# Eight of a layer's input projections move out of the recurrence's steps into retention and grouped attention

**Trace summary.** The page is one execution under the profiler, slowest core; times in us unless marked ns, Lnnn a source line. Parts: engine busy times, 40 slices in busy tenths (PEclk is TensorE's granted clock), DMA queues, the critical chain, the costliest instruction groups (busy, mean ns, idle before and its releaser), DMA issues. The chain is left out here.

```text
span 2145.4 us, 28579 instructions
## 1 busy us (share of the span) xinstructions
PE 1679.6 (78%) x9586; PEld 912.6 (43%) x9586; DVE 540.3 (25%) x1341; ACT 401.3 (19%) x694; POOL 197.0 (9%) x249
## 2 busy tenths in 40 slices
PE   4899997889957877777775589977867977777784
PEld 3345554434444433333332545553544433333332
DVE  2244544235441100100010322453532110010012
ACT  1331132233131110101101221132321110110111
POOL 0023310000001000000001001210001000000001
PEclk9899998589968999999998599985878999999996
DMA  6921125364147999999995321120057999999992
GB/s 261 322 98 76 40 80 208 144 256 176 59 176 299 404 410 411 404 411 405 411 407 234 137 79 61 58 79 0 1 216 283 410 420 419 416 408 412 416 419 112
DMA packets 87676, 538.40 MB, mean 251 GB/s; under 512 B 13352, under 2 KB 14632, under 8 KB 27584
## 3 DMA queue, kind: packets, MB, share of 16 engines
q1 hardware_dynamic: 71616, 496.65, 57.1%
q0 software_dynamic: 9008, 28.35, 4.0%
q10 hardware_dynamic: 6992, 12.62, 1.5%
HBM read 511.33 MB, written 26.25 MB: 251 GB/s over the span
## 5 line engine op out<-in xcount | busy, mean ns | idle before, releaser
L574 PE MATMUL bank<-ring,featT 128*64 128x256 f32 (+1 forms) x2560 | 368.5, 434 | 101.7 <-DMA ring<-in_w_expert 72.7
L574 PE MATMUL bank<-featT 128*64 128x512 f32 (+5 forms) x1248 | 258.9, 509 | 52.2 <-DVE featT L1857 23.6
L574 PEld LDWEIGHTS bank<-ring,featT 128*64 128x64 f32 x2560 | 175.3, 139 | 283.9 <-DMA ring<-in_w_expert 129.9
L574 PE MATMUL bank<-hT,ring 128*128 128x512 f32 (+1 forms) x672 | 263.5, 549 | 19.5 <-ACT hT L976 18.6
L1852 DVE TENSOR_TENSOR featT<-featT,bank 128x256 f32<-128x256 f32 x64 | 26.9, 421 | 863.2 <-PE bank L574 863.2
L574 PEld LDWEIGHTS bank<-hT,ring 128*128 128x128 f32 x672 | 129.2, 196 | 138.9 <-issue 121.8
L574 PEld LDWEIGHTS bank<-featT 128*64 128x64 f32 (+2 forms) x1248 | 102.0, 151 | 177.8 <-issue 88.0
L574 PE MATMUL bank<-mats,sq 128*128 128x1 f32 (+1 forms) x376 | 72.2, 323 | 58.6 <-SPq L506 28.0
L574 PE MATMUL bank<-ring,hT 128*128 128x512 f32 (+1 forms) x256 | 101.1, 550 | 0.0
L574 PEld LDWEIGHTS bank<-mats,sq 128*128 128x128 f32 x376 | 70.4, 289 | 67.6 <-SPq L506 28.0
L574 PE MATMUL bank<-scratch,featT 128*64 128x256 f32 x512 | 65.0, 398 | 38.5 <-DMA scratch<-in_w_expert 37.5
(11 more groups left out here) (225 smaller groups left out, 1692.8 us busy)
## 6 DMA issues: line engine op xcount, KB each, us to landing
ring<-in_w_expert SPq DMA_DIRECT2D x192, 1024.0 KB, 28.1
featT<-in_w_expert SPq DMA_DIRECT2D x96, 1024.0 KB, 28.6
ring<-in_w_mod SPq DMA_DIRECT2D x48, 1024.0 KB, 6.9
vtok<-in_w_expert SPq DMA_DIRECT2D x32, 1024.0 KB, 27.4
Wst<-in_w_expert SPq DMA_DIRECT2D x32, 1024.0 KB, 28.2
scratch<-in_w_expert SPq DMA_DIRECT2D x32, 1024.0 KB, 28.4
ring<-in_w_in SPq DMA_DIRECT2D x28, 1024.0 KB, 6.9
y_rows<-zeros POOLq DMA_DIRECT2D x1, 12288.0 KB, 48.9
```

What stands on the lines that cost most here:

```text
L574: return pe.matmul(out, lhsT, rhs, start=start, stop=stop, skip_group_check=True, **kw)
```

**Timings so far.**

- median of 3 runs: 2148.24 us (2145.38 to 2150.49)
- profiled execution: 2147.13 us, span 2145.4 us, granted clock 0.9
- PE busy: 1679.6 us (78%)
- DVE busy: 540.3 us (25%)
- ACT busy: 401.3 us (19%)
- POOL busy: 197.0 us (9%)
- recurrence, layer 0 / layer 1: about 131 to 312 us / 1290 to 1429 us of the span
- retention and grouped attention, layer 0 / 1: about 312 to 463 us / 1429 to 1513 us

**Computes.**

```python
mod = jnp.dot(jax.nn.silu(c), w_mod) + b_mod            # 6 parts per layer, and the same for c_ctx
h = modulate(rms_norm(x, norm1_g), sh1, sc1)
p = split_columns(jnp.dot(h, w_in))                     # hc, pc likewise for the context
o_ret, oc_ret = retention_mixer(p[0:4], ...)            # readout: rms_norm(o) * silu(g)
o_gqa, oc_gqa = gqa_mixer(p[4:7], ...)
o_hg, oc_hg = hgrn2_mixer(p[7:12], ...)                 # the recurrence; readout: rms_norm(o) * silu(g)
o_df, oc_df = diff_mixer(p[12:15], ...)
x = x + g1 * jnp.dot(jnp.concatenate([o_ret, o_gqa, o_hg, o_df], axis=-1), w_out)
...
y = routed_moe(jnp.concatenate([h2, h2c], axis=0), ...) # top-2 of 32 experts
x = x + g2 * y
```

**Patch.** The order of the projections and the columns of `w_in` change, so that the gates `HG`, `RG` and the queries and keys `DQ`, `DK` of differential attention come last. These eight go to the four slots of retention and to early slots of `gqa`. In layer 0 modulation units take slots of the recurrence (7), `gqa` (8) and `df` (5). The order in which SyncE loads units is now derived from the slots. Retention waits for the rotation of seven tiles only; the last four rotations have a scratch of their own, as the first one overlaps with `prob`. Two readout norms of `gqa`'s slots come closer together.

```diff
--- before.py
+++ after.py
@@ -52,11 +52,6 @@
 
 
 MOD_LATER = [(0, u) for u in range(MOD_FIRST, 12)] + [(1, u) for u in range(12)]
-DENSE = [
-    [("mod", 0, u) for u in range(MOD_FIRST)] + [("in", 0, i) for i in range(7)] + [("mod", *lu) for lu in MOD_LATER]
-    + [("out", 0, i) for i in range(2)],
-    [("in", 1, i) for i in range(7)] + [("out", 1, i) for i in range(2)],
-]
 LEVELS = [0, 1, 2, 4, 8, 16, 32, 64]
 TINY = 2.0 ** -63
 
@@ -80,7 +75,6 @@
     qk_arg=18, qk_exp=18, dec=16, dec_free=8, mix_read=1, x_mixed=1,
     mask=1, idx=1, table=1, scores=1, scores_T=1, y_all=1,
     x_done=1, one_hots=1, normed=6)
-assert all(2 * len(d) % RING == 0 for d in DENSE)
 
 
 def max_blocks(n_tokens):
@@ -110,14 +104,14 @@
     [("feat", HQ), ("feat", HQ + 1), ("feat", ZF), ("feat", ZF + 1)],
     [("feat", ZB), ("feat", ZB + 1), ("feat", GQ), ("feat", GQ + 1)],
     [("v", 1, t) for t in range(4)],
-    [("feat", GK), ("feat", DQ), ("feat", DQ + 1), ("feat", DK)],
-    [("feat", DK + 1), ("feat", RQ), ("feat", RQ + 1), ("feat", RK)],
+    [("feat", GK), ("feat", RQ), ("feat", RQ + 1), ("feat", RK)],
     [("feat", RK + 1)] + [("v", 0, t) for t in range(4)],
-    [("feat", RG), ("feat", RG + 1), ("feat", HG), ("feat", HG + 1)]]
+    [("feat", HG), ("feat", HG + 1), ("feat", RG), ("feat", RG + 1)],
+    [("feat", DQ), ("feat", DQ + 1), ("feat", DK), ("feat", DK + 1)]]
 PROJECTED = [item for chunk in CHUNKS for item in chunk]
 PROJ_FIRST, PROJ_LEAD, PROJ_BESIDE = PROJECTED[:6], PROJECTED[6:8], PROJECTED[8:]
 FEAT_AT = {item[1]: n for n, item in enumerate(x for x in PROJECTED if x[0] == "feat")}
-ROPED = [GQ, GQ + 1, GK, DQ, DQ + 1, DK, DK + 1, RQ, RQ + 1, RK, RK + 1]
+ROPED = [GQ, GQ + 1, GK, RQ, RQ + 1, RK, RK + 1, DQ, DQ + 1, DK, DK + 1]
 
 
 def chunk_of(item):
@@ -144,26 +138,52 @@
 
     df = df_slot(L)
     slots = [[] for _ in range(2 * df - GQA_SLOT)]
-    for k, item in enumerate(PROJ_BESIDE):
-        slots[k * LEVEL_STEPS // len(PROJ_BESIDE)].append(item)
+    if L == 0:
+        hg = [0, 1, 2, 3, 6, 7, 8, 9, 12, 13, 14, 15, 16]
+        late = [19, 20, 21, 22] + [GQA_SLOT + x for x in (1, 3, 5, 7)]
+        mods = [4, 5, 10, 11, 17, 18, 23] + [GQA_SLOT + x for x in (0, 4, 6, 8, 10, 12, 14, 16)] + [df + x for x in (0, 1, 3, 5, 6)]
+        gss = 8
+    else:
+        hg = [0, 1, 3, 4, 6, 7, 9, 10, 12, 13, 15, 16, 18]
+        late = [20, 21, 22, 23] + [GQA_SLOT + x for x in (0, 2, 4, 6)]
+        mods, gss = [], 7
+    for slot, item in zip(hg + late, PROJ_BESIDE):
+        slots[slot].append(item)
+    done = {item[1]: slot for slot, item in zip(hg + late, PROJ_BESIDE) if item[0] == "feat"}
     for i in range(3):
-        slots[6].append(("gss", i))
-        slots[8 + i].append(("gsb", i))
-        slots[9 + i].append(("rope", ROPED[i]))
-    for n, f in enumerate(ROPED[3:]):
-        slots[12 + n].append(("rope", f))
+        slots[gss].append(("gss", i))
+        slots[gss + 2 + i].append(("gsb", i))
+        slots[gss + 3 + i].append(("rope", ROPED[i]))
+    for n, f in enumerate(ROPED[3:7]):
+        slots[(14 if L == 0 else 15) + n].append(("rope", f))
+    for f in ROPED[7:]:
+        slots[done[f] + 2].append(("rope", f))
     for x in range(4):
-        slots[GQA_SLOT + 1 + 2 * x].append(("oss", x))
-        slots[GQA_SLOT + 2 + 2 * x].append(("osb", x))
-    if L == 0:
-        at = [RET_SLOT + i for i in range(4)] + [GQA_SLOT + 2 * i for i in range(9)] + [df + i for i in range(7)]
-        for slot, lu in zip(at, MOD_LATER):
-            slots[slot].append(("mod", *lu))
-            slots[slot + 1].append(("mod_rows", *lu))
-            slots[slot + 2].append(("modT", *lu))
+        slots[GQA_SLOT + 1 + x].append(("oss", x))
+        slots[GQA_SLOT + 3 + x].append(("osb", x))
+    for slot, lu in zip(mods, MOD_LATER):
+        slots[slot].append(("mod", *lu))
+        slots[slot + 1].append(("mod_rows", *lu))
+        slots[slot + 2].append(("modT", *lu))
     for f in range(KD):
         slots[df + (9 if L == 0 else 1) + f].append(("outp", f))
     return slots
+
+
+def dense_order(L):
+
+    order = [("mod", 0, u) for u in range(MOD_FIRST)] if L == 0 else []
+    items = PROJ_FIRST + PROJ_LEAD + [item for slot in side_items(L) for item in slot]
+    for item in items:
+        if item[0] in ("feat", "v") and first_of_chunk(item):
+            order.append(("in", L, chunk_of(item)[0]))
+        elif item[0] == "mod":
+            order.append(item)
+    return order + [("out", L, i) for i in range(2)]
+
+
+DENSE = [dense_order(L) for L in range(LAYERS)]
+assert all(2 * len(d) % RING == 0 for d in DENSE)
 
 
 def softmax_steps(L, name):
@@ -338,7 +358,8 @@
         scratch = sb("scratch", [P, 7 * TOK])
         dec = scratch[:, 0:3 * TOK].rearrange("p (a b t) -> p a b t", a=3, b=2)
         prob = scratch[:, 0:6 * TOK].rearrange("p (b m t) -> p b m t", b=3, m=2)
-        rot = scratch[:, 0:TOK].rearrange("p (a t) -> p a t", a=2)
+        rot_early = scratch[:, 0:TOK].rearrange("p (a t) -> p a t", a=2)
+        rot_late = scratch[:, 6 * TOK:7 * TOK].rearrange("p (a t) -> p a t", a=2)
         fgs = scratch[:, 0:4 * TOK].rearrange("p (a t) -> p a t", a=4)
         qk = scratch[:, TOK:7 * TOK].rearrange("p (b a t) -> p b a t", b=3, a=2)
         hn = scratch[:, 5 * TOK:7 * TOK].rearrange("p (a t) -> p a t", a=2)
@@ -646,13 +667,12 @@
                     pe.wait_ge(sem("small_ready"), 1)
 
 
-                base = first_unit[("in", L, 0)]
                 pe.wait_ge(sem("h_ready"), L * PER_LAYER["h_ready"] + KD)
 
                 def project(item):
 
                     c, c0, w = chunk_of(item)
-                    n = base + 2 * c
+                    n = first_unit[("in", L, c)]
                     ps = begin(L, *item)
                     if first_of_chunk(item):
                         arrived(n)
@@ -798,7 +818,7 @@
                             end(last[hh], (L, "hl", j, lev, hh))
                         side(m)
                     value_product("hg", j)
-                pe.wait_ge(sem("roped"), L * PER_LAYER["roped"] + len(ROPED))
+                pe.wait_ge(sem("roped"), L * PER_LAYER["roped"] + 7)
                 for j in range(2):
                     for hh in range(2):
                         r = slice(HD * hh, HD * hh + HD)
@@ -813,6 +833,7 @@
                         side(RET_SLOT + 2 * j + hh)
                     value_product("ret", j)
                 attention("gqa")
+                pe.wait_ge(sem("roped"), L * PER_LAYER["roped"] + len(ROPED))
 
                 attention("df")
                 for x in range(4, len(NORMED)):
@@ -1445,6 +1466,7 @@
                     cs = 0 if f < DQ else 2
                     x = featT[:, f, SEG:TOK]
                     n = ROPED.index(f) % 2
+                    rot = rot_early if f < DQ else rot_late
                     did(dve.tensor_tensor(rot[:, n, :], bank(key)[:, 0:SEG], rope[:, cs + 1, :], ALU.mult))
                     did(dve.tensor_tensor(x, x, rope[:, cs, :], ALU.mult))
                     release(key)
@@ -1959,8 +1981,8 @@
 
     w_in = np.concatenate([
         col(1536, 256), col(1792, 256), col(2048, 256), gq, col(2304, 256), col(3328, 256),
-        col(1280, 128), col(2816, 256), col(3072, 256), col(0, 256), col(256, 256),
-        col(512, 256), col(1408, 128), col(768, 256), col(2560, 256)], axis=2)
+        col(1280, 128), col(0, 256), col(256, 256), col(512, 256), col(1408, 128),
+        col(2560, 256), col(768, 256), col(2816, 256), col(3072, 256)], axis=2)
     both = np.concatenate([a["ctx"][0], a["x"][0]], 0)
     twice = lambda g: np.concatenate([g, g], 1).T
     arrays = {
```

**Outcome.** The edit saved 0.53% of the run time.

The changed kernel took 2137.13 us (median of 6 runs, 2132.69 to 2143.65), the one before 2149.02 us in the same rounds (2145.38 to 2153.2): a ratio of 0.9947, 95% interval 0.9927 to 0.9967. That is 12 us faster, where 60 us were forecast. The profiled execution of the changed kernel, 2143.65 us, is the slowest of its six. It began its first projections at 70.38 us, the profiled one of before at 67.00 us, so its stages are compared by their lengths.

The account below looks back on a forecast made before the run. TensorE's order of work and waits were taken as the bound. Layer 1 gains 28 us (20 idle, 8 clock), layer 0 32 us (-36 + 57 - 26 - 17 - 10): 60 us in all, so 2088 us, range 2064 to 2118 us.

Parts of the forecast that it names:

- Where the kernel was bound: TensorE's order and waits set the pace; recurrences nearly full, retention and grouped attention idle at low clock; gain passes through whole.
- Idle time fills by 20 of 30 us in layer 1 and 17 of 27 us in layer 0: Retention and grouped attention: moved work fills 20 of 30 us idle in layer 1, 17 of 27 us in layer 0.
- New idle time in the recurrence: Steps left without a projection (seven in layer 1) may lay open the GpSimd, ScalarE, VectorE chain; no size, only wider range.
- The clock gives back 8 and 10 us: Retention and later stages: denser TensorE lifts the clock of old work, worth about 8 us in layer 1, 10 in layer 0.
- Sizes of the moved work: Layer 1: 37 us of projections leave the recurrence; layer 0: 57 us leave, seven modulation units enter, the stretch shrinks 36 us.
- The strongest slower case: Moved projections run at low clock, 94 us costing 188, only 57 us idle filled: near 2185 us; slower given 0.03.

**Why the prediction was wrong.**

The forecast was 2088 us, 60 us faster; measured were 12 us. The main cause: moving the projections and modulation units was worth nothing net, since it cost as much in new idle time and low clock as it gave back. With the moves alone, the readout norms left in their old slots, the kernel took 2151.4 us against 2148.2 us (ratio 1.0007, 0.9987 to 1.0028); over the eight attention stages its idle time was 74.6 us against 76.3, its TensorE busy time 648.2 us against 640.2. The gain of the change is that of a small edit beside them, four norms' products in neighbouring steps of grouped attention: alone in the kernel before it gave 2135.2 us against 2148.9 us (0.9935), no less than the whole change (0.9947).

- **Where the kernel was bound: right.** TensorE's order and waits set the pace, retention and grouped attention held the idle time and low clock, and the change passed through to the end: the experts' stage kept its length within 1 us.
- **"Idle time fills by 20 of 30 us in layer 1 and 17 of 27 us in layer 0": wrong, the step that failed.** In the two stages together 12.2 and 4.1 us filled. I read the 11.5 us wait before a value product as typical of both stages and subtracted idle time by stage, as if any work in the stage could go into it. That wait is retention's, whose idle time in layer 1 was two such waits, and retention did fill (27.6 to 11.0 us over both layers). Grouped attention, whose longest wait for a square was 2.7 us, kept its idle time (18.4 and 11.0 us before, 18.9 and 10.9 us after). Its largest entry was a set of short waits inside a step, for the square that ScalarE makes for a readout norm, and a projection in another step does not reach them: in layer 1 such a wait was 0.6 us with one directly ahead, 2.4 and 1.9 us without. In layer 0 these waits shrank from 9.4 to 5.9 us, but TensorE then waited 4.3 us for the transfer of a modulation unit, for which the forecast had no term. With all four late projections directly ahead of the norms, and one modulation unit a step later, the kernel took 2125.1 us against 2150.9 us (0.9881), 12 us below the changed one: the waits for squares fell from 11.0 to 5.2 us over both layers, the wait for the transfer was gone, and 8.5 us of layer 0's shorter stage were clock. Which of the two edits gave the clock back was not tried apart.
- **New idle time in the recurrence: named, but given no price.** The prediction had the steps that are left without a projection only as a reason for a wider range. The new idle time was 14.5 us (6.5 to 21.0 over both layers) and ate nearly all that retention had won. Rather more than half of it had its cause in ScalarE's order and not in a slow chain: ScalarE's list had the copy of a projection, which waits for TensorE, ahead of exponentials whose arguments were there. With the copies one step later on ScalarE, the kernel took 2123.2 us against 2150.9 us (0.9871), 14 us below the changed one, layer 1's recurrence 119.4 us in place of 128.6, and the two recurrences had 13.3 us of idle time in place of 21.0. What the other 6.8 us above the 6.5 us of before come from was not tried apart.
- **"The clock gives back 8 and 10 us": wrong as a sum.** All of TensorE's busy time in the eight stages fell by 4.2 us. The granted clock rose where work came in (0.54 to 0.81 in layer 1's grouped attention) and fell in two stages that gave work up: 0.98 to 0.93 in layer 1's recurrence, 0.95 to 0.84 in layer 0's differential attention, whose modulation units were thinned from seven in a row to five with gaps. (Layer 0's recurrence kept its 0.98.) In differential attention two units fewer made the stage 5.5 us longer; with the five in a row it took 95.9 us in place of 105.2.
- **Sizes of the moved work.** In layer 0 seven projections left the recurrence, not eight, and six modulation units came in, not seven; the stage shrank by 30.8 us, forecast 36. Layer 1's shrank by 22.5 us of the 37 us moved out: the rest is the idle time above and the clock.
- **Overlooked: the norms.** I read the edit that puts them closer together as an accompaniment, of two norms where it moves four, and gave it no term. It gave 14 us (2135.2 us against 2148.9 us).
- **The strongest slower case**, all moved work at the low clock, did not occur; a projection of 7.13 us took 7.03 to 8.73 us in its new places, one of 3.72 us 3.72 to 5.52 us.

Most of the expected 60 us can be had with the same projections moved. With three edits together (ScalarE's copies one step later, the late projections directly ahead of the norms, the five modulation units in a row) the changed kernel took 2101.0 us against 2148.2 us (0.978), 47 us less than before and 36 us less than the change. And moving the four gates alone into retention, with a projection in 17 of the recurrence's 20 slots, gave 2115.8 us against 2150.9 us (0.9832), the closer norms included: to add the four projections of differential attention, and spread the modulation units for them, cost 21.7 us in layer 0, of which 9.8 us were idle time and 11.9 us clock.

What stays open: how the closer norms act, as they shorten layer 0's grouped attention when alone (113.0 to 105.9 us) and mostly layer 1's in the changed kernel (74.5 to 66.9 us); the norms alone gained 14 us by the medians, of which the profiled spans show only 6; what the gates alone would give without the closer norms; and why the gates alone left layer 0's grouped attention at 98.2 us, when norms alone left it at 105.9 us with the same nine modulation units.

**What to carry to other kernels.**

Idle time of a stage is not a pool: before filler work is moved, find the instruction that waits and how long each single wait is, and put the filler directly ahead of it in that engine's order; then look what the stage that gives the work up will wait for, above all copies of results that stand ahead of ready work on an in-order engine. Count the clock over all stages, as work taken out of one can cost there what it gives in another. And price every edit of a change by itself, the small ones that came along too: here the smallest alone gave as much as the whole.

**What the runs showed of the hardware.**

TensorE's clock fell in a stretch with hardly any idle time. In the changed kernel's grouped attention of layer 0 the granted clock was 0.50 from 430.71 to 457 us, while TensorE was busy for 24.2 of 26.3 us and no gap was over 1.11 us. In the 6 us before it fell TensorE ran short groups with gaps of 0.3 to 0.8 us at a clock of 1.00. Every modulation unit in that stretch takes 3.64 us, which is 1.92 us at the high clock:

```profile
424.21 1.92 PE L595 MATMUL bank<-ring,ccs 128*32 128x512 f32 x16
...
432.48 3.64 PE L595 MATMUL bank<-ring,ccs 128*32 128x512 f32 x16
```

The two durations are near a ratio of two (1.9), as of the 1.2 and 2.4 GHz levels. The Trainium skill, "TensorE: Matmul & The Clock Gate", Part 1, says that the default state is throttled and that activity releases the throttle. The trace agrees: the recurrence of layer 0, 150 us busy of 157 us, ran at 0.98. The stretch above adds that small matmuls with short gaps did not keep it released here. How close together the units stood made the difference in one pair of kernels: in layer 0's differential attention five modulation units in successive steps ran at 1.92 us each, of the same five with steps between them three took 3.0 to 3.6 us.
